# Expert weights stored with each partition's 16 KB together, in a two-layer hybrid backbone with a mixture of experts

**Profile.** How to read it: one execution, slowest core, us unless ns; L and a number is a source line. 1 busy time by engine, 2 the same in 40 slices (tenths; PEclk the granted TensorE clock), 3 DMA queues, 4 the chain that set the end, 5 groups by cost and what they waited for, 6 DMA issues and landing times. The chain is left out here.

```text
span 2425.9 us, 24630 instructions
## 1 busy us (share of the span) xinstructions
PE 2112.2 (87%) x9466; PEld 1096.1 (45%) x9466; DVE 543.2 (22%) x1352; ACT 488.6 (20%) x985; POOL 14.9 (1%) x22
## 2 busy tenths in 40 slices
PE   6999999989997899999997799999787888887885
PEld 3556444565443333333332458777673333333332
DVE  2200223364424211111110320323633101001002
ACT  3111233322003111111110312242202111111111
POOL 0000000000000000000000000000000000000000
PEclk9999999989998999999999899999897999999997
DMA  8343321100342699999996234441082999999992
GB/s 344 139 163 114 127 107 70 60 28 27 132 171 110 243 397 396 398 397 397 399 398 253 103 132 150 170 157 35 27 300 75 397 396 398 397 397 399 398 397 104
DMA packets 198757, 563.96 MB, mean 232 GB/s; under 512 B 7584, under 2 KB 7584, under 8 KB 184480
## 3 DMA queue, kind: packets, MB, share of 16 engines
q1 hardware_dynamic: 196240, 552.81, 60.3%
q0 software_dynamic: 2448, 10.22, 1.1%
HBM read 541.24 MB, written 21.76 MB: 232 GB/s over the span
## 5 line engine op out<-in xcount | busy, mean ns | idle before, releaser
L644 PE MATMUL psum<-hT,ring 128*128 128x512 f32 (+1 forms) x1664 | 596.3, 515 | 15.5 <-ACT hT L1151 9.0
L644 PEld LDWEIGHTS psum<-hT,ring 128*128 128x128 f32 x1664 | 317.8, 195 | 254.4 <-issue 225.5
L644 PE MATMUL psum<-slotA,mix 128*64 128x512 f32 x1536 | 357.1, 615 | 50.7 <-DMA slotA<-w_down_dram 49.1
L644 PE MATMUL psum<-slotB,mix 128*64 128x512 f32 x1536 | 351.7, 607 | 42.8 <-DMA slotB<-w_down_dram 41.7
L1151 ACT ACTIVATE mix<-psum 128x512 f32<-128x512 f32 (+2 forms) x290 | 149.4, 537 | 1052.6 <-PE psum L644 1014.8
L644 PEld LDWEIGHTS psum<-slotA,mix 128*64 128x64 f32 x1536 | 120.6, 141 | 262.9 <-issue 262.9
L644 PEld LDWEIGHTS psum<-slotB,mix 128*64 128x64 f32 x1536 | 119.2, 139 | 251.8 <-issue 251.7
L644 PE MATMUL psum<-hT,mix 128*64 128x512 f32 x768 | 180.6, 602 | 9.3 <-DVE mix L1840 9.3
L1844 DVE TENSOR_TENSOR mix<-mix,psum 64x512 f32<-64x512 f32 x64 | 44.2, 691 | 564.2 <-ACT mix L1151 564.2
L644 PE MATMUL psum<-mix,ring 128*128 128x512 f32 (+1 forms) x384 | 129.0, 497 | 12.8 <-DVEq L1903 7.5
L647 PE MATMUL psum<-consts,mix 64*128 64x64 f32 (+2 forms) x566 | 81.8, 271 | 64.8 <-DVE mix L1991 35.0
(11 more groups left out here) (187 smaller groups left out, 1115.6 us busy)
## 6 DMA issues: line engine op xcount, KB each, us to landing
slotA<-w_gate_dram SPq DMA_DIRECT2D x32, 2048.0 KB, 15.0
slotA<-w_up_dram SPq DMA_DIRECT2D x32, 2048.0 KB, 19.9
slotA<-w_down_dram SPq DMA_DIRECT2D x32, 2048.0 KB, 17.1
slotB<-w_gate_dram SPq DMA_DIRECT2D x32, 2048.0 KB, 15.1
slotB<-w_up_dram SPq DMA_DIRECT2D x32, 2048.0 KB, 20.0
slotB<-w_down_dram SPq DMA_DIRECT2D x32, 2048.0 KB, 17.2
ring<-win_dram SPq DMA_DIRECT2D x52, 1024.0 KB, 7.0
slotA<-wmod_dram SPq DMA_DIRECT2D x40, 1024.0 KB, 4.9
```

The costliest lines, as they stand in the source:

```text
L644: return nc.tensor.matmul(o, a, b, start=start, stop=stop)
```

**Timings so far.**

| | before |
|---|---|
| median of 3 runs | 2423.5 us (2423.15 to 2424.37) |
| span of the profiled execution | 2425.9 us |
| TensorE matmul busy | 2112.2 us (87%) |
| VectorE busy | 543.2 us (22%) |
| ScalarE busy | 488.6 us (20%) |
| DMA traffic | 563.96 MB, mean 232 GB/s |
| DMA packets | 198757, of which 184480 in the class under 8 KB |
| chain that ended last, by engine | PE 18%, DMA 12% |

**Computes.**

```python
def run_block(args):
    xblk, e = args
    return (jax.nn.silu(xblk @ w_gate[e]) * (xblk @ w_up[e])) @ w_down[e]
```

**Modification.** In memory, `w_gate` and `w_up` of one expert were 1024 rows of 512 float32 (2 KB), `w_down` 512 rows of 1024 (4 KB). Row k*128 + p goes to partition p, so a partition's 16 KB came as 8 runs of 2 KB or 4 runs of 4 KB. Now the host stores them by partition, and a partition's 16 KB is one run. What lands on chip, and where, is the same; the order of the loads and all waits are the same.

```diff
             def expert(l, s, e, full, parts=(0, 1, 2)):
 
                 for i in parts:
-                    w, n = ((w_gate, FE), (w_up, FE), (w_down, D))[i]
-                    src = w[bass.ds(l * E + e, 1), :, :].rearrange("a (k p) f -> p (a k) f", p=P)
-                    sp.dma_start(cut((slotA, slotB)[s], 4096 * i, 4096 // n, n), src).then_inc(full, 16)
+                    src = (w_gate, w_up, w_down)[i][bass.ds(l * E + e, 1), :, :].rearrange("a p f -> (a p) f")
+                    sp.dma_start((slotA, slotB)[s][:, 4096 * i:4096 * (i + 1)], src).then_inc(full, 16)
...
+    def chunks(w, k):
+
+        l, e, _, n = w.shape
+        return np.ascontiguousarray(w.reshape(l * E, k, P, n).transpose(0, 2, 1, 3)).reshape(l * E, P, k * n)
...
-        "w_gate": a("w_e_gate").reshape(L * E, D, FE), "w_up": a("w_e_up").reshape(L * E, D, FE),
-        "w_down": a("w_e_down").reshape(L * E, FE, D),
+        "w_gate": chunks(a("w_e_gate"), KC), "w_up": chunks(a("w_e_up"), KC), "w_down": chunks(a("w_e_down"), FE // P),
```

**After the run.** The kernel now needs 2.9% less time.

| | before | after |
|---|---|---|
| median of four runs | 2423.32 us (2421.61 to 2424.37) | 2352.16 us (2348.66 to 2354.61) |
| span of the profiled execution | 2425.9 us | 2352.4 us |
| ratio | | 0.9713, 95% interval 0.97 to 0.9726 |

The kernel is 71.2 us faster, about 2.9%. One more run of the kernel before was timed beside the changed one, so its median differs slightly from the three runs shown above.

The account below looks back on a forecast made before the run. The prediction took full DMA engines to bound both expert loops: 60 experts times 1.0 us saves 58 us, less 3 us for PE's near tie and clock, giving 2369 us, with 2355 to 2405 us holding it 8 times in 10.

Parts of the forecast that it names:

- DMA sets the pace in both loops before the change: Both expert loops: DMA engines always busy (share 1.04) at 397 GB/s, 16.5 us an expert; PE waits 0.92 us for slotB's down weights.
- An expert gains 1.0 us, because the long runs will move 422 GB/s: Expert loads in both loops: at the kernel start's 422 GB/s an expert takes 15.5 us, 1.0 us less.
- the forecast's 58 us for the loops: Both expert loops: 60 experts times 1.0 us, 58 us saved at 422 GB/s.
- the count of 60: Both expert loops: each loads 30 experts after its first gate loads, and all 60 gain 1.0 us.
- 3 us taken off: Layer 0's loop: 3 us less gain, as PE becomes nearly tied and its clock may dip with less idle time.
- Runs cost something, and no byte or wait goes away: Expert loads: the change removes no byte and no wait, and leaves 384 runs for an expert in place of 2560.
- PE allows nearly all of the gain: Layer 0's loop: PE's own pace is 15.3 us an expert; layer 1 has fewer matmuls.
- The room that the prediction gave layer 0: Layer 0's loop: at most about 1.1 us gained an expert before PE binds.
- Loads before the loops have slack and bring nothing: Loads ahead of the expert loops: they have slack, so the change saves no time there.
- The other side: stores hold the rate, or 16 KB runs spread worse: Both loops: rate stays 397 GB/s or drops, time near 2430 us; chance within 0.2% 0.09, slower 0.04.
- once read and once written: Expert traffic: 6.29 MB of weights plus the 0.26 MB store, given as 6.55 MB an expert.

**Why the prediction was right in kind and too small.**

The main cause of the measured gain of 71.2 us is the number of runs, that is, of pieces contiguous in memory. With 384 runs for an expert in place of 2560, an expert's 6.55 MB take 15.30 us of full DMA engines in place of 16.52 us, and in both loops, but for their first few experts, PE waited for just that. From first to last gate load the two loops became 66.2 us shorter. It is the number and not the place: with a partition's pieces side by side, but still 2560 runs of 2 and 4 KB, the kernel took 2423.06 us, as before the change.

The runs of one expert (the 128 of the store come on top each time), and the period in the loops' steady part, the mean of both loops:

```
runs of an expert's weights   us per expert   GB/s   kernel, us
384   (16 KB)                 15.30           428    2352.16
768   (8 KB)                  15.50           423    2362.86
2560  (2 and 4 KB, before)    16.52           397    2423.32
3072  (2 KB)                  16.78           390    2441.63
```

From the first row to the third, 1.22 us * 16 engines / 2176 runs is 9.0 ns of one engine for each run. From the first to the second it is 0.20 * 16 / 384 = 8.3 ns, from the third to the fourth 0.26 * 16 / 512 = 8.1 ns. What is left at no runs is 15.30 - (384 + 128) * 9.0 ns / 16 = 15.01 us for 6.55 MB, 437 GB/s, or 15.08 us and 434 GB/s if the store's 128 runs cost nothing beside their bytes. The Trainium skill, "DMA: Bandwidth & Descriptors", section "Specifications", puts the ceiling of the path into the on-chip memory at 435 GB/s; the 434 to 437 extrapolated here agree with that within the error of such a fit. Its section "Why small descriptors are slow (HBM only)" names a fixed overhead of about 3 cycles for each packet; at the 850 MHz of the first section, an estimate, that would be 3.5 ns if a run is a packet, and the runs here show 8.1 to 9.0 ns, so the measurement decides.

Point by point:

- **DMA sets the pace in both loops before the change.** Right. The engines were full at 397 GB/s, and PE waited about 1 us for each expert in layer 0 and 2.3 us on average, up to 2.8 us, in layer 1.
- **An expert gains 1.0 us, because the long runs will move 422 GB/s.** This is the step that failed. 422 GB/s was read from weights in 8 KB runs at the kernel's start and was taken for 16 KB runs. With 8 KB runs for the experts the loops did give 423 GB/s and the kernel 2362.86 us. With 16 KB runs half as many run costs are paid, the rate is 428 GB/s and the gain 1.22 us. Over all 60 experts the missing 0.2 us would be 12 us. But not all 60 gained: the first four periods of layer 0's loop were 15.30 us before the change too, and the first of layer 1's 13.57 us in both. So the forecast's 58 us for the loops met a measured 66.2 us, 8 us more, and the count of 60, too high, hid a part of the error by luck. The remainder of the 17 us by which the forecast of 2369 us was too high lies in the 3 us taken off and in the 7.3 us saved outside the loops, judged further down; the time fell just below its range, which began at 2355 us.
- **Runs cost something, and no byte or wait goes away.** Right, the traffic is 563.96 MB in both. The counts (2560 and 384 runs) and the two rates (397 and 422 GB/s) stood side by side, so the cost of a run could have been worked out: 16.52 us is 2560 + 128 run costs and 6.55 MB, and 422 GB/s is a run cost for each 8 KB. Solved for the run cost this gives 8.4 ns, and 15.4 us for 384 runs, against the measured 15.30. The sum stopped one step short. The 422 itself is a loose reading of 10 us windows: the same loads, which the change does not touch, read 428 and 421 GB/s in the trace after.
- **PE allows nearly all of the gain.** Right, and closer than thought. The room that the prediction gave layer 0, about 1.1 us an expert, should have read 1.2 us (16.5 - 15.3), and all of it was used: layer 0's loop now runs at PE's own 15.30 us and has no wait for weights. With the stores left out as well it still ran at 15.30 us, while layer 1's went to 14.68 us.
- **3 us taken off for the tie with PE and a lower clock.** Nothing of the kind came, and no run shows this term. The granted clock is 1.00 in both loops after the change, and in layer 1 it rose from 0.97, while PE's busy share rose from 84% to 88%. Layer 1's clock can hardly have had a part in the gain, since PE waited for weights there before and waits still.
- **Loads before the loops have slack and bring nothing.** Wrong by a few us. Ahead of layer 1's loop, experts 0 and 1 are loaded among the branch and output weights. The chains of waits pass through those loads in both kernels: PE went on at 1781.19 + 6.86 us before only when a branch chunk had landed, and an output chunk took until 1816.91 + 7.36 us. Outside the two loops 7.3 us were saved, of which 4.0 us lie between them. About 2 us of that go with the number of runs: from expert 0's gate load to the first gate load of layer 1's loop it took 111.6 us before, 111.4 us with 2560 runs side by side and 111.3 us with 3072, but 109.0 us with 768 runs and 109.4 us with 384. The 2.6 us behind the last gate load can't be laid to the runs: with 2560 runs side by side that stretch took 73.9 us, where it took 76.1 us before and 73.5 us after. The others were not taken apart. The lines of the chain before, start, length and what it waited for:

```profile
1781.19 6.86 DMA ring<-wbr_dram
...
1816.91 7.36 DMA ring<-wout_dram
```

- **The other side: stores hold the rate, or 16 KB runs spread worse.** Neither. Without the stores the rate stayed at 428 GB/s in layer 1, and 16 KB runs gave a higher rate than 8 KB ones, 428 against 423 GB/s.
- **A wording.** The prediction counts the store "once read and once written"; the 6.55 MB used hold its 0.26 MB once, and that is what fits the rates.

**What to carry to other kernels.**

Where DMA engines are full, count the runs as well as the bytes: here each run cost 8 to 9 ns of an engine beside its bytes, so 2 KB runs lose about 11% to it (9.0 ns against 75 ns for 2048 B at 27.3 GB/s, the extrapolated 437 GB/s shared by 16 engines) and 16 KB runs about 1.5%. Rates seen elsewhere in the same trace give that cost, if the runs' lengths differ; take the cost and not the rate, and apply it to the new number of runs. Then ask at which period the next engine binds: in layer 0 that was 15.30 us, just where this change arrived, so a further saving of bytes or runs pays in layer 1's loop alone of the two, as leaving the stores out showed (15.30 us still in layer 0, 14.68 us in layer 1).

**What the runs showed of the hardware.**

- The cost of a run is about the same from 2 to 16 KB (8.1 to 9.0 ns), and does not care whether 256 bytes lie between a partition's pieces or they lie 256 to 512 KB apart (2423.06 and 2422.82 us). Where in the engine it arises was not tested. The pace at which the runs are handed to the engines does not by itself set it: 3072 runs were out in 16.78 us, 5.5 ns a run, and at that pace 2560 runs would take 14.0 us, but the expert took 16.52 us.
- The sync engine is held in issuing when a load of many runs has others ahead of it: in layer 0's steady loop the issue of slotA's up load took 5.59 us before (1024 runs) and 0.43 us after (128 runs). The same 1024 runs took 0.53 us to issue at the start of the loop, where fewer loads were under way, and 256 runs took 0.42 us even in the steady loop. What holds the issue was not tested. The lines of the timelines, first before and then after:

```profile
1036.40 5.59 SPq L551 DMA_DIRECT2D slotA<-w_up_dram  x1
```

```profile
1023.43 0.43 SPq L550 DMA_DIRECT2D slotA<-w_up_dram  x1
```

- The time from issue to landing fell by about 5 us a load, far more than the 0.4 us that the rate alone gives for 2 MB. The rows of the DMA issues, before and then after, with the median us to landing last:

```profile
slotA<-w_gate_dram SPq DMA_DIRECT2D x32, 2048.0 KB, 15.0
slotA<-w_up_dram SPq DMA_DIRECT2D x32, 2048.0 KB, 19.9
slotA<-w_down_dram SPq DMA_DIRECT2D x32, 2048.0 KB, 17.1
```

```profile
slotA<-w_gate_dram SPq DMA_DIRECT2D x32, 2048.0 KB, 9.7
slotA<-w_up_dram SPq DMA_DIRECT2D x32, 2048.0 KB, 14.2
slotA<-w_down_dram SPq DMA_DIRECT2D x32, 2048.0 KB, 11.1
```

A load's landing time is mostly the queue ahead of it: at 428 GB/s its own 2 MB take 4.9 us, and at 397 GB/s 5.3 us. That the backlog is shorter because DMA no longer lags behind PE, as in layer 0 now, is likely and not shown.
